# Hybrid mLSTM/HGRN2 encoder block: spreading the mLSTM window rows over the partitions by DMA from DRAM in place of a selecting matmul

## The diff under test

The six `mb` steps leave TensorE's list, and the constant `sel` is no longer loaded. In stage 1 GpSimd stores the rows to a DRAM tensor (six small DMAs), and at the start of stage 2 it issues three DMAs, each of which reads 8 rows of 130 or 131 numbers for every one of the 128 partitions: into `E`, into every second row of `qw`, and into `em`. VectorE's and ScalarE's work on the rows follows other steps (`ROW_WORK`) and reads and writes SBUF in place.

```diff
-          ("mc",), ("O", 1), ("mb", 0, 0), ("hL", 3), ("O", 2), ("mb", 0, 1), ("hL", 4), ("O", 3), ("mb", 2, 0), ("mb", 2, 1), ("hL", 5),
-          ("HG", 0), ("hL", 6), ("mb", 1, 0), ("mb", 1, 1), ("mSA",), ("HG", 1), ...
+          ("mc",), ("O", 1), ("hL", 3), ("O", 2), ("hL", 4), ("O", 3), ("hL", 5), ("HG", 0), ("hL", 6), ("mSA",), ("HG", 1), ...
+ROW_WORK = {("O", 1): [(0, 0)], ("O", 2): [(0, 1)], ("hL", 6): [(1, 0), (1, 1)]}
...
+        row_dram = nc.dram_tensor("window_rows", (2 * ML_HEADS, 3, WIN + 1), F32, kind="Internal").ap()
...
-                    for t, src in ((sel, A["row_select"]), (lmask[:], ...), (cmask[:, :, 1:], ...)):
+                    for t, src in ((lmask[:], ...), (cmask[:, :, 1:], ...)):
...
-                if kind == "mb":
-                    pe.wait_ge(late_ld, 48)
-                    pe.wait_ge(w_wm, 1)
-                    w = WIN + (j == 1)
-                    for h in range(ML_HEADS):
-                        ins = mm(two(n, 2 * w)[:, h // 2, h % 2 * w:(h % 2 + 1) * w], sel[:, a[1], h], rowr[:, j, 0:w], True, True)
-                    return ins
...
-                elif kind == "mb" and j == 2:
-                    done(n)
-                    A_(em[:, a[1]]..., two(n, 2 * WIN), ACT.Copy).then_inc(em_done, 1)
...
             for j in range(ML_HEADS):
+                if j == 1:
+                    pool.wait_ge(w_wm, 2)
+                    for d in range(2):
+                        for i, w in enumerate((WIN, WIN + 1, WIN)):
+                            pool.dma_start(row_dram[d * ML_HEADS:(d + 1) * ML_HEADS, i, 0:w], rowr[BWD * d:BWD * d + ML_HEADS, i, 0:w]).then_inc(rows_out, 16)
...
             pool.wait_ge(pe_done, STAGE1)
+            spread = lambda i, w: bass.AP(row_dram.tensor, i * (WIN + 1), [[0, P], [3 * (WIN + 1), 2 * ML_HEADS], [1, w]])
+            pool.wait_ge(rows_out, 96)
+            pool.dma_start(E[:].rearrange("p d h t -> p (d h) t"), spread(0, WIN)).then_inc(e_in, 16)
+            pool.dma_start(view(qw, 0, [2 * WIN, 2 * ML_HEADS], [1, WIN + 1]), spread(1, WIN + 1)).then_inc(qw_in, 16)
+            pool.dma_start(em[:].rearrange("p d h t -> p (d h) t"), spread(2, WIN)).then_inc(em_done, 16)
...
-                elif kind == "mb" and j == 0:
-                    done(n)
-                    ...
-                        line.free(TT(E[:, d, hs], src[:, bk]..., bc(ccol[:, ...], [P, 2, WIN]), ALU.add))
+                    if j == 0:
+                        dve.wait_ge(c_col, 1)
+                        dve.wait_ge(e_in, 16)
+                        line(TT(E[:, d], E[:, d], bc(ccol[:, ...], [P, ML_HEADS, WIN]), ALU.add))
...
-                        line.free(TT(qw[:, d, 2 * h:2 * h + 2], qT[:, 2 * h:2 * h + 2], row..., ALU.mult))
+                    dve.wait_ge(qw_in, 16)
+                    line(dve.tensor_copy(eh[:, d], view(qw, d * KT * WIN + WIN, [2 * WIN, ML_HEADS])))
+                    line(TT(odd, q_odd, even, ALU.mult))
+                    line(TT(even, q_even, even, ALU.mult))
```

More of the change, by code:

```diff
@@ L73 @@
 STEPS += [("HQ", 0), ("HQ", 1), ("HQ", 2), ("HQ", 3), ("Q", 0), ("Q", 1), ("hD",), ("hL", 0), ("Q", 2), ("hL", 1), ("Q", 3), ("O", 0), ("hL", 2),
[2 rows of a table removed]
+          ("mc",), ("O", 1), ("hL", 3), ("O", 2), ("hL", 4), ("O", 3), ("hL", 5), ("HG", 0), ("hL", 6), ("mSA",), ("HG", 1), ("hXA",), ("hXB",), ("hT",), ("hx",), ("mN", 0), ("mN", 1),
           ("HG", 2), ("mN", 2), ("mN", 3), ("ho", 0), ("ho", 1), ("HG", 3), ("msq",), ("hsq", 0), ("hsq", 1)]
@@ L295, in build @@
                 Xf = sb("Xf", [P, 2, HG_HEADS, WIN], F32, c1)
-                xf0 = Xf[:]
-                sel = bass.AP(xf0.tensor, 0, [[xf0.ap[0][0], ROWS], [ML_HEADS * P, 2], [P, ML_HEADS], [1, P]])
                 Xx = sb("Xx", [P, 2, HG_HEADS, 2], F32, c1)
@@ L386, in build @@
                              "p_done", "m_h", "m_sq")]
+        rows_out, e_in, qw_in = [sem(n) for n in ("rows_out", "e_in", "qw_in")]
         y_m, y_h, mem_sq, mem_z, mem_hi, mem_lo, kx_done, vx_done, mg_done, x2_done, nsq, nrs, u_done = [
@@ L449, in _ @@
                     sp.wait_ge(pe_done, STAGE1)
-                    for t, src in ((sel, A["row_select"]), (lmask[:], A["level_mask"]), (cmask[:, :, 1:], A["causal_mask"][:, 0, :, 0:WIN - 1])):
+                    for t, src in ((lmask[:], A["level_mask"]), (cmask[:, :, 1:], A["causal_mask"][:, 0, :, 0:WIN - 1])):
                         sp.dma_start(t, src).then_inc(late_ld, 16)
@@ L962, in window_rows @@
                 act.wait_ge(w_rows, 1)
-                A_(rowr[:, 1], rowr[:, 1], ACT.Exp)
+                A_(rowr[:, 1], rowr[:, 1], ACT.Exp).then_inc(w_wm, 1)
                 A_(rowr[:, 2, 0:WIN], rowr[:, 2, 0:WIN], ACT.Exp).then_inc(w_wm, 1)
@@ L1107, in step @@
                     release(n, hT_done, 1)
-                elif kind == "mb" and j == 0:
-                    d = a[1]
-                    act.wait_ge(e_arg, d + 1)
-                    A_(E[:, d], E[:, d], ACT.Exp).then_inc(e_exp, 1)
-                elif kind == "mb" and j == 2:
-                    done(n)
-                    A_(em[:, a[1]].rearrange("p (b h) t -> p b (h t)", b=2), two(n, 2 * WIN), ACT.Copy).then_inc(em_done, 1)
-                    release(n, em_done, a[1] + 1)
                 elif kind == "msq":
@@ L1208, in step @@
                     act.wait_ge(fin_st, 32)
+                for row, d in ROW_WORK.get((kind, *a), []):
+                    if row == 0:
+                        act.wait_ge(e_arg, d + 1)
+                        A_(E[:, d], E[:, d], ACT.Exp).then_inc(e_exp, 1)
                 for h in FREED_BY.get((kind, *a), []) if kind != "KX" else ():
@@ L1551, in level @@
                     dve.wait_ge(h_diag, 1)
-                    dve.wait_ge(late_ld, 48)
+                    dve.wait_ge(late_ld, 32)
                     ins = dve.copy_predicated(Am[:, :, 1:1 + P].rearrange("p c (i b) -> p c i b", b=2), view(lmask, 0, [0, HG_HEADS], [2, P // 2], [1, 2]),
@@ L1697, in step @@
                         TT(yh[:], yh[:], rs2[:], ALU.mult).then_inc(y_h, 1)
-                elif kind == "mb" and j == 0:
+                elif kind == "mb":
                     d = a[1]
-                    r = BWD * d
-                    done(n)
[L1703 to L1717, removed]
-                    dve.wait_ge(qk_ready, 8)
[L1719 to L1725, removed]
@@ new lines, in step @@
+                    if j == 0:
+                        dve.wait_ge(c_col, 1)
+                        dve.wait_ge(e_in, 16)
+                        line(TT(E[:, d], E[:, d], bc(ccol[:, BWD * d:BWD * d + ML_HEADS].rearrange("p (h o) -> p h o", o=1), [P, ML_HEADS, WIN]), ALU.add))
+                        dve.wait_ge(late_ld, 32)
+                        line(TT(E[:, d], E[:, d], view(cmask, d * WIN, [0, ML_HEADS], [1, WIN]), ALU.min))
+                        dve.sem_inc(e_arg, 1)
+                        return
@@ new lines, in step @@
+                    dve.wait_ge(qk_ready, 8)
+                    dve.wait_ge(qw_in, 16)
+                    even, odd = [view(qw, (d * KT + i) * WIN, [2 * WIN, ML_HEADS], [1, WIN]) for i in range(2)]
+                    q_even, q_odd = [view(qT, i * WIN, [2 * WIN, ML_HEADS], [1, WIN]) for i in range(2)]
+                    line(dve.tensor_copy(eh[:, d], view(qw, d * KT * WIN + WIN, [2 * WIN, ML_HEADS])))
+                    line(TT(odd, q_odd, even, ALU.mult))
+                    line(TT(even, q_even, even, ALU.mult))
@@ L1748, in step @@
                     done(n)
-                    dve.wait_ge(em_done, 2)
+                    dve.wait_ge(em_done, 16)
                     src = two(n, 3 * WIN).rearrange("p d (i t) -> p d i t", i=3)
@@ L1863, in step @@
                         STT(y[:, c], pair_of(n)[:, c], fin[:, 0:1], gfin[:, c], ALU.mult, ALU.mult).then_inc(y_done, 1)
+                for row, d in ROW_WORK.get((kind, *a), []):
+                    step(n, "mb", row, d)
                 for h in FREED_BY.get((kind, *a), []):
```

## What the kernel has to compute

```python
log_d   = where(causal, bcum[..., :, None] - bcum[..., None, :] + ic[..., None, :], -inf)
m_inter = bcum + m_st[..., None]
m_t     = maximum(m_inter, max(log_d, axis=-1))
dmat    = exp(log_d - m_t[..., None])
sc      = einsum('bhtd,bhsd->bhts', qc, kc) * dmat
w_inter = exp(m_inter - m_t)
num = einsum('bhts,bhsv->bhtv', sc, vc) + w_inter[..., None] * einsum('bhtk,bhkv->bhtv', qc, c_st)
den = sum(sc, axis=-1) + w_inter * einsum('bhtk,bhk->bht', qc, n_st)
hc  = num / maximum(abs(den), exp(-m_t))[..., None]
```

## Where the time went without the edit

| | |
|---|---|
| time, median of 3 runs (all) | 906.71 us (902.22, 960.42, 906.71) |
| profiled execution, its own time | 899.14 us |
| its span, slowest core | 897.0 us (cores 886.7 to 897.0) |
| mean granted TensorE clock, cores | 0.981 to 0.990 |
| TensorE matmul busy | 853.3 us (95%) |
| VectorE busy | 421.1 us (47%) |
| ScalarE busy | 288.3 us (32%) |
| GpSimd busy | 15.6 us (2%) |
| moved by DMA | 119.37 MB, mean 133 GB/s |
| chain that ended last | PE 82%, DVE 7%, DMA 6%, ACT 3% |

### Its profile

One profiled execution on the slowest core, in us unless ns is written; L12 is line 12 of the kernel. 1 busy time (PEld: TensorE's weight loads), 2 busy tenths in 40 slices (PEclk: granted clock), 3 DMA queues, 4 the chain that ended last, 5 costly groups with the idle time before them and its releaser, 6 DMA issues.

```text
span 897.0 us, 14990 instructions; the slowest of 8 cores (886.7 to 897.0 us)
## 1 busy us (share of the span) xinstructions
PE 853.3 (95%) x6320; PEld 807.5 (90%) x6320; DVE 421.1 (47%) x719; ACT 288.3 (32%) x471; POOL 15.6 (2%) x34
## 2 busy tenths in 40 slices
PE   4999899999999999999998999998999988999997
PEld 3887899989998899988898999997999976989996
DVE  6979551164411653036602875760525222365654
ACT  6572542215322152222332250041214232132223
POOL 0000000000000000000002000000000000000000
PEclk9999899999999999999999998998999989999999
DMA  8410141001310031100009642157786551799781
GB/s 265 147 44 1 47 142 48 2 0 66 123 48 1 1 126 64 48 1 16 33 3 292 218 180 94 49 194 259 254 294 222 178 198 47 243 334 352 296 337 58
DMA packets 19753, 119.37 MB, mean 133 GB/s; under 512 B 3652, under 2 KB 4164, under 8 KB 6248
## 3 DMA queue, kind: packets, MB, share of 16 engines
q1 hardware_dynamic: 18312, 115.76, 37.6%
q0 software_dynamic: 944, 2.13, 0.9%
q10 hardware_dynamic: 432, 0.52, 0.2%
HBM read 117.87 MB, written 0.52 MB: 132 GB/s over the span
## 4 chain that ended last, share of the span: by engine, by line
PE 82%; DVE 7%; DMA 6%; ACT 3%; issue 1%; SPq 1%; DVEq 0%; ACTq 0%
PE ps L472 76%; PE ps L565 4%; DMA xall<-in_x_all 2%; PE ps L570 2%; DMA raw<-in_w_MG 1%; DMA raw<-in_w_UA 1%; DMA raw<-in_w_HQ 1%; DVE rs L1393 1%; DMA raw<-in_w_VX 1%; DVE xall L1383 0%; DVE wlo L1302 0%; SPq L429 0%; ACT fo L1034 0%; DVE zlo L1388 0%; DVE kcv L1496 0%
## 5 line engine op out<-in xcount | busy, mean ns | idle before, releaser
L472 PE MATMUL ps<-whi,zhi 128*128 128x256 f32 (+1 forms) x608 | 175.1, 288 | 0.0
L472 PE MATMUL ps<-wlo,zhi 128*128 128x256 f32 (+1 forms) x608 | 172.9, 284 | 0.0
L472 PE MATMUL ps<-whi,zlo 128*128 128x256 f32 (+1 forms) x608 | 172.8, 284 | 0.0
L472 PE MATMUL ps<-zw,raw 128*128 128x130 f32 (+1 forms) x1024 | 121.5, 280 | 7.6 <-DMA raw<-in_w_MG 4.4
L472 PEld LDWEIGHTS ps<-zw,raw 128*128 128x128 f32 x1024 | 119.3, 195 | 8.8 <-issue 7.6
L472 PEld LDWEIGHTS ps<-whi,zhi 128*128 128x128 f32 x608 | 117.5, 193 | 1.3 <-DVE wlo L1302 0.7
L472 PEld LDWEIGHTS ps<-wlo,zhi 128*128 128x128 f32 x608 | 117.6, 193 | 0.6 <-issue 0.2
L472 PEld LDWEIGHTS ps<-whi,zlo 128*128 128x128 f32 x608 | 117.5, 193 | 0.0
L1302 DVE TENSOR_TENSOR wlo<-raw,whi 128x1024 fp32r<-128x1024 f32 x40 | 48.6, 1224 | 140.6 <-ACT whi L882 140.3
L472 PEld LDWEIGHTS ps<-u,raw 128*128 128x128 f32 x832 | 97.3, 195 | 5.9 <-ACTq L1227 3.6
L472 PE MATMUL ps<-u,raw 128*128 128x130 f32 (+1 forms) x832 | 97.9, 279 | 4.7 <-ACTq L1227 3.4
(11 more groups left out here) (352 smaller groups left out, 1212.0 us busy)
## 6 DMA issues: line engine op xcount, KB each, us to landing
raw<-in_w_UA SPq DMA_DIRECT2D x11, 1024.0 KB, 8.3
raw<-in_w_UG SPq DMA_DIRECT2D x11, 1024.0 KB, 6.3
rawd<-in_w_DN SPq DMA_DIRECT2D x11, 1024.0 KB, 8.9
raw<-in_w_MG SPq DMA_DIRECT2D x8, 1024.0 KB, 5.3
xall<-in_x_all SPq DMA_DIRECT2D x8, 512.5 KB, 13.1
raw<-in_w_K SPq DMA_DIRECT2D x4, 1024.0 KB, 7.2
raw<-in_w_B SPq DMA_DIRECT2D x4, 1024.0 KB, 8.3
raw<-in_w_F SPq DMA_DIRECT2D x4, 1024.0 KB, 5.8
```

What stands on the lines that cost most here:

```text
L472: return pe.matmul(o, l, r, start=start, stop=stop)
```

## Timing with the edit

The edit cost 0.54% of the run time.

The changed kernel takes 908.72 us (median of 21 executions) against 904.89 us of the kernel before (21). So counted, the changed kernel takes 1.0054 times as long, 95% interval 1.0037 to 1.0070. It is a little slower, clear of the noise.

The account below looks back on a forecast made before the run. The prediction took TensorE to set the time where the change acts, between 534 and 550 us. About 6 us lost to panel waits against 4 to 5 gained gave 908 us, range 897 to 920.

Parts of the forecast that it names:

- What TensorE sheds: Between 534 and 550 us: 48 matmul records fewer save 6.1 us; VectorE holds TensorE up, so 3 to 5 gained.
- What the loads cost: From about 472 us: three spreading loads, 1.45 MB more, 5.1 us at 286 GB/s; 4 to 8 us more panel waiting.
- no difference to speak of: Whole kernel: about 6 us lost, 4 to 5 gained, 908 us; within 2%, chance 0.91.
- The likeness taken from the trace: At 602.79 us GpSimd loads about 1.5 MB; TensorE waits 4.43 us, then takes 10.32 us for 64 records instead of 7.3.
- The strongest way to the other side: Small pieces cost far more than their bytes, `E` late for VectorE at about 520 us: some 20 us, 928 us; chance 0.07.

## Looking back

### Why the prediction was right in its time and wrong in one of its terms

The main cause of the outcome: the three loads that spread the rows, 1.6 MB, run beside the weight panels that TensorE is about to need, in a stretch where the DMA engines are already 90% busy. The last `HQ` panel comes late, `hD`, the first step behind the `HQ` and `Q` panels ahead of the tree, starts 12.0 us later in the mean of the cores, and the 5.2 us saved by TensorE's shorter list do not make up for it. With the loads added to the old kernel, and nothing else but the small stores, it took 1.5% longer (1.0127 to 1.0173), about 13.5 us; with the loads left out of the changed kernel (ones in place of the rows) two executions took 6.6 us less than the kernel before. The whole was 0.54% slower (0.37 to 0.70), 908.72 us where 908 had been forecast with a range of 897 to 920.

Point by point:

- What TensorE sheds: forecast 6.1 us from 48 records, of which 3 to 5 come back because VectorE is in the way. From `hD` to `hT`, a short step behind the tree, TensorE takes 50.7 us for 55.9 in the mean of the cores: 5.2 us back. The reason holds too: on the slowest core TensorE waits 1.79 and 0.27 us at `hT` and the step behind it for VectorE to free its PSUM pairs, waits that were not there before, and that stay when the loads are left out. The forecast places all 48 records between 534 and 550 us; only 16 of them stood there, the others from 518 us on, where TensorE was busy throughout as well, so its sum is not touched.
- What the loads cost: forecast 4 to 8 us more of waiting for `HQ` and `Q` panels, about 6. This term was mis-sized by half: the panel waits grew by 10.0 us in the mean of the cores (from 1.4 to 11.4), and the work behind them by some 2 more, 12.0 in all at `hD`. So "no difference to speak of" missed a loss of 0.54%, about 4.9 us, where 1 to 2 had been forecast. That the time came out so near owes something to luck: it was counted from 906.71 us, the median of three executions of the kernel before, where 21 gave 904.89.
- Why it was mis-sized. The sum took the rate of the whole stretch, 286 GB/s, for the added bytes: 5.1 us. What the panels lost is time of the DMA engines. The loads held them for 159 engine-us (one engine busy for 1 us) in the mean of the cores, 9.9 us of all sixteen, and the panel waits grew by 10.0; the panels themselves went at 19.8 GB/s an engine on the slowest core, before and after. Three things were left out.
  - First, all 128 partitions read the same few KB. Added to the old kernel, the loads hold the engines for 159 engine-us, the panel waits grow by 11.0 us, and `hD` comes 13.8 us later; with each partition reading rows of its own, from a weight tensor, the same bytes take 105 engine-us (6.5 us of all sixteen), the waits grow by 6.9 and `hD` comes 9.6 later. Whether it is the repeated reading or the place of the small tensor in DRAM is not shown apart.
  - Second, the queue. With the same loads issued by ScalarE, in packets of 515 bytes instead of GpSimd's of 3.7 KB, the old kernel took 0.96% longer instead of 1.5%, and the panel waits ahead of `hD` were 5.1 us in the mean instead of 12.5. That was so although the issue of the third load held ScalarE for 17 to 19 us, for which TensorE waited 1.3 to 3.0 us more on seven cores. The Trainium skill, page "DMA: Bandwidth & Descriptors", section "Queues, rings and completion order", says that each DMA engine goes round-robin between the queues and switches only when it has drained a whole packet. The two runs fit it, since the queue with the smaller packets held the panels up less, but they do not show it: on that queue the loads were also issued more slowly and landed later (22 to 41 us after their issue for 12 to 23).
  - Third, the clock. On the slowest core TensorE's granted clock is 0.50 (1.2 GHz) in most of the long wait and for the first records behind it, and 1.00 again from 506 us on, where it had been 1.00 from 470 to 550 us in the kernel before; the 96 records behind the wait took 13.48 us there, 13.3 in the mean of the cores, for some 11.0.
- The likeness taken from the trace, the wait for an `MG` panel beside GpSimd's loads of the memory tokens and the window, gave the sign and the mechanism, with records that run slow after a wait among it, but its 4.43 us were too small a measure. Those loads read each byte once and held the engines for less: 95 engine-us for 1.59 MB (13.2% of 595 to 640 us in the kernel before), where the spreading loads took 159 for 1.60.
- The strongest way to the other side, short pieces that cost far more than their bytes and rows in `E` that come too late for VectorE, did not happen. On the slowest core the load into `E` lands 12.8 us after its issue at 472.25 us, and VectorE first reads it at 533.8. With the eight pieces of a partition joined to one of 4160 bytes the loads held the engines about as long (24 to 28% of the stretch for 26 to 30%), and `hD` started at the same 506.8 us. The Trainium skill, page "DMA: Bandwidth & Descriptors", section "Specifications", gives 512 bytes as the smallest transfer at full rate; these pieces have 520 or 524, and the two runs agree in so far as pieces eight times as long gained next to nothing, though GpSimd's queue sent both in packets of 3.7 KB.

Open: why cores 1, 5 and 7 waited 6.9 to 8.9 us and the others 11.4 to 16.2 (they came to the loads 1.9 to 3.1 us sooner than their neighbours 0, 4 and 6, and in the old kernel with the loads, too, the sooner core of each such pair waited less); and whether there is a moment for the loads that costs nothing. Issued some 24 us later, the loads made two of four cores wait 5 us for an `O` panel instead, and the one execution took 902.04 us beside 901.1 of the kernel before. Later moments, fewer bytes early (only `E` is wanted before the last tree levels), or both, were not tried.

### What to carry to other kernels

Moving work from a full engine to an "idle" DMA is priced at the stretch where the transfers run, not by the mean over the kernel: here DMA moved 133 GB/s on average, but in those 30 us it was 90% busy and TensorE was waiting for a panel already. Price such transfers by the engine time that a like transfer takes, with its sharing of source rows and its queue, rather than by bytes over the rate of the stretch: with GpSimd's queue, a sixteenth of the loads' engine time (6.5 to 9.9 us) came within about 1 us of what the panel waits grew by (6.9 to 11.0) in four kernels. Add the records that run at a lower clock after a wait. The two halves of a change, one adding only the new load to the old kernel and one leaving it out of the new, tell the gain and the price apart in two runs.

### What the runs showed of the hardware that was not expected

- 1.60 MB read 128 times from the same few KB of DRAM took 156 engine-us on the slowest core of the changed kernel (10.3 GB/s an engine); as much from distinct rows of a weight tensor, added to the old kernel in the same number of packets, 104 (15.4 GB/s); the panels beside the first went at 19.8.
- Pieces of 520 and of 4160 bytes left GpSimd's queue in the same 496 packets and cost nearly the same (159 and 153 engine-us in the mean of the cores); on ScalarE's queue pieces of 520 bytes went as packets of their own.
- Three loads of 0.5 MB each, issued in a row by ScalarE in a stretch of busy DMA, held ScalarE for 17 to 19 us at the third; the same three on GpSimd took 0.9 us each to issue.
